# Four local changes to the order of a three-block sequence kernel: split remainders, moved taps, a later norm sum, and a norm by columns

### What does this kernel compute?

```python
def rms_norm(x, g):                                   # first norm, and with 1e-6 the last one
    y = x * lax.rsqrt(jnp.mean(x * x, axis=-1, keepdims=True) + NORM_EPS)
    return y * g
def swiglu(x, w_gate, w_up, w_down):                  # first feed-forward
    return (jax.nn.silu(x @ w_gate) * (x @ w_up)) @ w_down
# block 1: feed-forward, then RWKV-7 time mix and sliding-window attention, feed-forward
# block 2: gated recurrence and spatial gating, MLP
# block 3: layer 0 = S5 and SSD mixers on h @ w_in (the SSD input passes a 4-tap causal
#          convolution), layer 1 = retention, then the final rms_norm
def third_block(x, ...):
    ...
    h = h + y.astype(h.dtype)
    return rmsnorm_3(h, final_norm_w)
```

### What was edited?

GpSimd subtracts each weight slot in two instructions of half the width, and reports after the second. The SSD convolution's taps of block 16 run on VectorE after the last low parts of the gate product's input instead of before them. The first norm's sum over partitions is issued after the second weight slot of the product, instead of after the first. The remainder of the time mix output product's first slot moves from the end of the first stage to the next stage, where it stands, with the one after it, behind the attention's scaling. The last norm sums squares to one column per 128 tokens (tokens on partitions), takes reciprocal and root on 128 x 4 values, spreads them by four diagonal matrices and four matmuls with ones into a PSUM bank, and the final scaling reads that bank. An extra one-column ScalarE copy stands at the head of its list in the first stage.

```diff
--- before.py
+++ after.py
@@ -424,9 +424,11 @@
 
     def rest_slot(self, pool, s, r, ahead, width):
 
-        raw, rest, hi = (m[:, n, 0:width] for m, n in ((self.weight_ring, r), (self.r.weight_ring, r), (self.r.weight_hi, ahead)))
         pool.wait_ge(self.weights_rounded, s + 1)
-        self.nc.gpsimd.tensor_tensor(rest, raw, hi, ALU.subtract).then_inc(self.weights_split, 1)
+        for at in (slice(0, width // 2), slice(width // 2, width)):
+            raw, rest, hi = (m[:, n, at] for m, n in ((self.weight_ring, r), (self.r.weight_ring, r), (self.r.weight_hi, ahead)))
+            ins = self.nc.gpsimd.tensor_tensor(rest, raw, hi, ALU.subtract)
+        ins.then_inc(self.weights_split, 1)
 
     def round_parts(self, act, g, op, read=None):
 
@@ -581,11 +583,11 @@
             self.one_load(sp, s, s % RING, self.width_of(s), s - RING + 1, flow.source(s))
             yield s
 
-    def flow_rests(self, pool, product):
+    def flow_rests(self, pool, product, ahead=1):
 
         if product.first == 0:
             self.rest_slot(pool, 0, 0, 0, self.width_of(0))
-        for s in range(product.first + 1, min(product.end + 1, self.n_slots)):
+        for s in range(product.first + 1, min(product.end + ahead, self.n_slots)):
             self.rest_slot(pool, s, s % RING, s % AHEAD, self.width_of(s))
             yield s - product.first - 1
 
@@ -852,6 +854,47 @@
         self.core.nc.scalar.activation(self.rstd, self.rstd, ACT.Sqrt).then_inc(self.ready, 1)
 
 
+class Columns:
+
+
+
+
+
+    def __init__(self, core, name, cols, diagonal, bank, wide, eps):
+        self.core, self.cols, self.diagonal, self.wide, self.eps = core, cols, diagonal, wide, eps
+        self.n = len(diagonal)
+        self.sums = core.acc[:, bank, 0:self.n]
+        self.rows = [core.acc[:, bank + 1 + i // 4, (i % 4) * P:(i % 4 + 1) * P] for i in range(self.n)]
+        self.summed, self.step, self.inv, self.spread, self.ready = (core.sem(f"{name}_{n}") for n in ("summed", "step", "inv", "spread", "ready"))
+
+    def pe_add(self, pe, squares, at, first, last):
+        for n in range(NCH):
+            ins = pe.matmul(self.sums[:, at + n:at + n + 1], squares[:, n * P:(n + 1) * P], self.core.ones[:, 0:1],
+                            start=first and n == 0, stop=last and n == NCH - 1, skip_group_check=True)
+        if last:
+            ins.then_inc(self.summed, 1)
+
+    def dve_inverse(self, dve):
+        v = self.core.nc.vector
+        mine = Steps(dve, self.step)
+        dve.wait_ge(self.summed, 1)
+        mine.then(v.tensor_scalar(self.cols, self.sums, 1.0 / self.wide, self.eps, ALU.mult, ALU.add))
+        v.reciprocal(self.cols, self.cols).then_inc(self.inv, 1)
+
+    def act_diagonal(self, act):
+        s = self.core.nc.scalar
+        act.wait_ge(self.inv, 1)
+        s.activation(self.cols, self.cols, ACT.Sqrt).then_inc(self.spread, 1)
+        act.wait_ge(self.spread, 1)
+        for i, to in enumerate(self.diagonal):
+            s.activation(to, self.core.eye[:, :], ACT.Copy, scale=self.cols[:, i:i + 1]).then_inc(self.spread, 1)
+
+    def pe_rows(self, pe):
+        for i, (to, row) in enumerate(zip(self.diagonal, self.rows)):
+            pe.wait_ge(self.spread, i + 2)
+            pe.matmul(row, self.core.ones[:, :], to, start=True, stop=True).then_inc(self.ready, 1)
+
+
 class Twice:
 
 
@@ -946,6 +989,7 @@
 
         core, v, pr = self.core, self.core.nc.vector, self.product
         chunks = [b * self.mb + m for m in range(self.mb)]
+        added = [c for c in chunks if c < self.norm.adds]
         of = lambda c: self.squares[c % len(self.squares)]
         dve.wait_ge(core.products_done, pr.done(b))
         for m, c in enumerate(chunks):
@@ -956,7 +1000,7 @@
         if self.following is not None:
             for c in chunks:
                 core.split_lo(dve, self.following, c)
-        for c in chunks:
+        for c in added:
             dve.wait_ge(self.squared, c + 1)
             if c:
                 dve.wait_ge(self.norm.added, len(self.totals) * c)
@@ -1569,7 +1613,7 @@
 
             steps = side()
             for product in flow.products:
-                for at in core.flow_rests(pool, product):
+                for at in core.flow_rests(pool, product, 0 if product is mix else 1):
                     if product is up and at == 1:
                         rows.pool_zero(pool)
                     if product is mix and at in MIX_POOL_AT:
@@ -1629,7 +1673,7 @@
             steps = side()
             for product, norm in ((up, norm1), (down, None), (mix, norm2)):
                 for at in core.flow_products(pe, product):
-                    if at == 0 and norm is not None:
+                    if at == (1 if product is up else 0) and norm is not None:
                         norm.pe_sum(pe)
                     if product is up:
                         rows.pe_slot(pe, at)
@@ -1695,6 +1739,7 @@
                 exps(3)
                 yield
 
+            nc.scalar.activation(core.small[:, 255:256], core.ones[:, 0:1], ACT.Copy)
             act.wait_ge(core.vec_loaded, 16)
             for k in range(DC):
                 act.wait_ge(core.x_loaded[k // 2], 16)
@@ -2272,7 +2317,6 @@
                 nc.gpsimd.tensor_tensor(duo(RW_ATN, d), duo(RW_AT, d), rep(C(f"level{level}")), ALU.mult).then_inc(q["atn"], 1)
             if n == 0:
                 att.pool_queries(pool)
-                next(rests(pool))
             elif n >= 2:
                 att.pool_scale(pool, n - 2)
         att.pool_scale(pool, 3)
@@ -2285,6 +2329,9 @@
             pool.wait_ge(core.input_rounded, out1.split(k))
             nc.gpsimd.tensor_tensor(out1.op.lo(k), out1.op.x(k), out1.op.hi(k), ALU.subtract).then_inc(core.input_split, 1)
 
+        s = out1.first
+        core.rest_slot(pool, s, s % RING, s % AHEAD, core.width_of(s))
+        next(rests(pool))
         for k in range(PAIRS, DC):
             low(k)
         next(rests(pool))
@@ -3799,7 +3846,7 @@
             self.dve_evict(dve, at // 2)
         if at in (5, 9, 10):
             next(self.dt, None)
-        if at % 2 == 0 and AB_X < at // 2 <= AB_X + 5:
+        if at % 2 == 0 and AB_X < at // 2 <= AB_X + 4:
             self.dve_taps(dve, at // 2 - 1)
         for _ in range(SCAN_AT.get(at, 0)):
             next(self.scan, None)
@@ -3882,9 +3929,11 @@
     flow = Flow(core, ab.product, glu, to_a, to_b, heads, last)
     gate_part = GluPart(core, "glu", glu, to_a)
     norm = Deferred(core, "ret", p[:, 24, :], 1e-6)
-    final = Deferred(core, "final", p[:, 24, :], 1e-6)
+    final = Columns(core, "final", small[:, 56:60], [p[:, 27, n * P:(n + 1) * P] for n in range(NCH)], 4, D, 1e-6)
+    final.total, final.added, final.adds = p[:, 24, :], core.sem("final_added"), 0
     first_part = ResidualPart(core, "ab_out", to_b, 1.0, norm, heads, [p[:, 25 + n, :] for n in range(2)])
     last_part = ResidualPart(core, "ret_out", last, 1.0, final, None, [p[:, 25 + n, :] for n in range(2)])
+    final.adds = DC - 2
 
     names = ("step", "columns", "scales", "rotated", "scores", "st", "kd", "o", "su", "state", "var", "std", "normed", "ot", "copied", "silu", "gated")
     q = {s: core.sem(f"rt_{s}") for s in names}
@@ -4009,9 +4058,14 @@
                     back(i - 1)
                 if 0 <= i < N:
                     mixed(i) if odd else keyed(i)
-            for _ in core.flow_products(pe, last):
-                pass
-            final.pe_sum(pe)
+            for at in core.flow_products(pe, last):
+                if at == last.n - 2:
+                    pe.wait_ge(final.added, DC - 2)
+                    final.pe_add(pe, final.total, 0, True, False)
+            for n in range(2):
+                pe.wait_ge(last_part.squared, DC - 1 + n)
+                final.pe_add(pe, last_part.squares[n], 0, False, n == 1)
+            final.pe_rows(pe)
 
         @block.scalar
         def _(act):
@@ -4118,7 +4172,7 @@
             split(heads.blocks - RET_GATES - 1)
             for at in core.flow_rounds(act, last):
                 last_part.act_slot(act, at)
-            final.act_root(act)
+            final.act_diagonal(act)
 
         @block.vector
         def _(dve):
@@ -4202,6 +4256,7 @@
                 ab.dve_slot(dve, at, glu)
             for k in range(4, DC):
                 core.split_lo(dve, glu, k)
+            ab.dve_taps(dve, AB_X + 4)
             ab.dve_taps(dve, AB_X + 5)
             gate_part.dve_block(dve, 0)
             ssd.dve_inputs(dve, 0)
@@ -4269,9 +4324,9 @@
             for b in range(last.blocks):
                 last_part.dve_block(dve, b)
             final.dve_inverse(dve)
-            dve.wait_ge(final.ready, 1)
+            dve.wait_ge(final.ready, NCH)
             for c in range(DC):
-                v.scalar_tensor_tensor(out=x[:, c, :], in0=x[:, c, :], scalar=core.vcol("final_norm_w", c), in1=final.rstd, op0=ALU.mult, op1=ALU.mult)
```

(1 more changed line is left out.)

### What does the profiler show before the change?

The page is one execution under the profiler, slowest core; times in us unless marked ns, Lnnn a source line. Parts: engine busy times, 40 slices in busy tenths (PEclk is TensorE's granted clock), DMA queues, the critical chain, the costliest instruction groups (busy, mean ns, idle before and its releaser), DMA issues. The chain is left out here.

```text
span 2816.3 us, 39094 instructions
## 1 busy us (share of the span) xinstructions
PE 2735.2 (97%) x16698; PEld 2235.5 (79%) x16698; DVE 1417.0 (50%) x1707; ACT 1003.1 (36%) x1386; POOL 1174.5 (42%) x511
## 2 busy tenths in 40 slices
PE   7999999889999999999999999999999999999997
PEld 6888887778888888777888888878887778888785
DVE  5864238775485436766515433126578645233422
ACT  4233234253333322446413433223326633222541
POOL 3444443643444444564444444444234324333342
PEclk9999999999999999999999999999999999999998
DMA  5644232101333322222223333335656212222232
GB/s 195 184 132 144 93 102 75 47 4 47 132 124 123 103 100 90 82 83 90 92 90 96 98 97 98 97 95 177 199 131 187 94 53 90 75 68 68 69 97 74
DMA packets 115213, 288.37 MB, mean 102 GB/s; under 512 B 34832, under 2 KB 46032, under 8 KB 114384
## 3 DMA queue, kind: packets, MB, share of 16 engines
q1 hardware_dynamic: 115040, 285.87, 32.2%
HBM read 261.94 MB, written 26.25 MB: 102 GB/s over the span
## 5 line engine op out<-in xcount | busy, mean ns | idle before, releaser
L429 POOL TENSOR_TENSOR weight_ring_r<-weight_ring,weight_hi_r 128x1024 fp32r<-128x1024 f32 (+2 forms) x412 | 1051.1, 2552 | 1519.4 <-ACT weight_hi_r L422 1514.5
L422 ACT ACTIVATE weight_hi_r<-weight_ring 128x1024 fp32r<-128x1024 f32 (+2 forms) x412 | 448.1, 1088 | 1466.1 <-PE acc L632 1093.7
L626 PE MATMUL acc<-p_r,weight_hi_r 128*128 128x512 f32 x1712 | 672.2, 393 | 13.9 <-ACT weight_hi_r L422 11.4
L627 PE MATMUL acc<-scr_r,weight_hi_r 128*128 128x512 f32 x1120 | 438.0, 391 | 0.0
L632 PE MATMUL acc<-p_r,weight_ring_r 128*128 128x512 f32 x1712 | 420.6, 389 | 0.0
L627 PE MATMUL acc<-p_r,weight_hi_r 128*128 128x512 f32 x1008 | 392.2, 389 | 0.0
L626 PEld LDWEIGHTS acc<-p_r,weight_hi_r 128*128 128x128 f32 x1712 | 322.4, 188 | 84.1 <-ACT weight_hi_r L422 11.9
L632 PEld LDWEIGHTS acc<-p_r,weight_ring_r 128*128 128x128 f32 x1712 | 321.4, 188 | 66.7
L627 PEld LDWEIGHTS acc<-scr_r,weight_hi_r 128*128 128x128 f32 x1120 | 211.5, 189 | 45.6 <-issue 2.6
L626 PE MATMUL acc<-scr_r,weight_hi_r 128*128 128x512 f32 x544 | 219.9, 404 | 3.1 <-ACT weight_hi_r L422 2.6
L627 PEld LDWEIGHTS acc<-p_r,weight_hi_r 128*128 128x128 f32 x1008 | 189.3, 188 | 39.1
(11 more groups left out here) (555 smaller groups left out, 3945.8 us busy)
## 6 DMA issues: line engine op xcount, KB each, us to landing
weight_ring<-in_weights SPq DMA_DIRECT2D x372, 512.0 KB, 3.5
weight_ring<-in_weights SPq DMA_DIRECT2D x32, 704.0 KB, 4.0
weight_ring<-in_weights SPq DMA_DIRECT2D x8, 640.0 KB, 3.9
s_inner<-p SPq DMA_DIRECT2D x16, 256.0 KB, 4.4
s_outer<-p SPq DMA_DIRECT2D x16, 256.0 KB, 2.8
s_inputs<-p SPq DMA_DIRECT2D x16, 256.0 KB, 2.6
p<-s_inputs SPq DMA_DIRECT2D x8, 512.0 KB, 5.4
p<-s_inner SPq DMA_DIRECT2D x8, 512.0 KB, 9.2
```

Source lines behind the costliest of these rows:

```text
L422: self.nc.scalar.activation(self.r.weight_hi[:, ahead, 0:width], self.weight_ring[:, r, 0:width], ACT.Copy)\
L429: self.nc.gpsimd.tensor_tensor(rest, raw, hi, ALU.subtract).then_inc(self.weights_split, 1)
L626: pe.matmul(product.out(b, m), hi, op.hi(kx), start=sub == 0 and k == 0, stop=False)
L627: pe.matmul(product.out(b, m), hi, op.lo(kx), start=False, stop=False)
```

### How fast was the old version?

| what | value |
|---|---|
| time, median of 3 runs | 2819.14 us (2818.08 to 2820.24) |
| the profiled execution's own time | 2818.07 us |
| its span | 2816.3 us |
| TensorE matmul busy | 2735.2 us (97%) |
| VectorE busy | 1417.0 us (50%) |
| GpSimd busy | 1174.5 us (42%), of it remainders of weights 1051.1 us in 412 instructions |
| ScalarE busy | 1003.1 us (36%) |
| granted TensorE clock, mean | 0.99 of full speed |

### Did it help?

New time over old: 0.9927, so faster.

The kernel takes 2799.35 us (median of 4 runs, 2795.78 to 2801.97), against 2819.69 us for the kernel before in the same comparison (4 runs, 2818.08 to 2823.57): a ratio of 0.9927, 95% interval 0.9915 to 0.9938, so 20.3 us less. The profiled execution after took 2801.97 us, the longest of its four; it lies 16.1 us of span ahead of the profiled one before.

A forecast was written before the change was run, and what follows sets the result against it. TensorE, busy 97% of the span, was taken as the bound. The terms 5.3 + 1.8 + 2.4 + 4.7 + 2.0 = 16.2 us, rounded down to 15 since gaps tend to reopen, gave 2804 us, range 2798 to 2812.

The forecast's parts named there:

- two largest terms: 5.3 us for block 16's taps behind the gate product's low parts, and 4.7 us for the chain behind the last matmul.
- Halves: GpSimd's weight remainders in two pieces let waiting VectorE instructions in sooner, shortening TensorE's remaining waits for VectorE: 2 us in all.
- Moved taps: At the gate product's entry, block 16's taps go behind the last low parts, so TensorE no longer stands for them: 5.3 us.
- the reader of the taps comes some 5 us later: At the gate product, the Silu that reads block 16's taps comes some 5 us after they end in the kernel before.
- Last norm by columns: Behind the last matmul, the 2.09 us sum and 3.36 us reciprocal go; scaling starts near 2798.9 instead of 2803.8: 4.7 us.
- the 0.2 us that the forecast took off for reading PSUM: At the final scaling, reading the factor from PSUM costs 0.2 us, taken off the last norm's gain to leave 4.7 us.
- First norm's sum a slot later: The first norm's sum waits 1.8 us for its last addition; a piece later the additions are long done: 1.8 us.
- Moved remainder: At the first feed-forward stage's end, one 2.38 us remainder moves to the next stage, where GpSimd has free time: 2.4 us.
- The risk that the prediction named: 412 more GpSimd instructions bring the weights' low halves late for TensorE; 0.05 us a piece gives 2825 us; slower, chance 0.03.

### Why was the prediction right in its time and wrong in its parts?

**The outcome.** The change made the kernel 20.3 us faster (2819.69 to 2799.35 us). The main cause is that GpSimd subtracts each weight slot in two instructions. Put alone into the kernel before, this took it to 2804.81 us (0.9953); taken alone out of the changed kernel, it left 2814.34 us (0.9975 where the full change has 0.9927). Both say 13 to 14 us, by their intervals some 9 to 18 us. That the two agree so closely is in part chance, as the halves alone bring a loss at the first norm that the full change does not have (below). I had forecast 2804 us, in a range of 2798 to 2812, which holds the measured time; but the sum behind it put 2 us on this part, and its two largest terms brought almost nothing. Errors on both sides cancelled, so that the time was hit is luck.

**Halves, forecast 2 us, measured 13 to 14 us.** The step that failed was to price them by TensorE's remaining waits for VectorE, at 1 to 2 us each and 2 us in all. The mechanism was named rightly, a VectorE instruction waits for the GpSimd instruction that is running, but its sum along a chain was left out, and so was the clock behind a wait. In the state scan VectorE runs one instruction after the other; an instruction with two inputs in SBUF took 0.63 us in the clear and up to 2.38 us when it met a remainder of 2.40 us, and at most 1.63 us with halves of 1.30 us. TensorE stood 2.41 us at the end of that chain, and soon after its granted clock was 0.50 for 6.7 us; with halves it did not stand and had 1.00. That one place gave 5.6 us in each of the six profiled kernels with split remainders and none in the one with whole remainders. The RWKV and attention stage (2.5 to 4.9 us with split remainders, 0.4 us without) and the sums of block 2 (2.4 to 6.1 us against -2.9 us) gave the most of the rest; there only the difference by stretch is shown, from single executions, and not the chain behind it.

The Trainium skill, SBUF — State Buffer, section "Who interferes with whom", says that a VectorE instruction with two SBUF inputs contends with a GpSimd instruction that reads SBUF, and that one with at most one SBUF input, outside the two-port modes, does not. The trace agrees: the scan's instruction with two SBUF inputs reached 2382 ns, its neighbour with one input in PSUM stayed between 620 and 689 ns. The same page of the Trainium skill, section "SBUF: two separate sides", says that the side which starts first gets the shared port pair for its whole instruction and that the other is blocked. The longest times of that scan instruction agree with it: 2.38, 1.63 and 1.16 us with whole, halved and quartered remainders.

**Moved taps, forecast 5.3 us, measured about zero.** The forecast was that, with the SSD taps behind the low parts of the gate product's input, TensorE would no longer stand for these. Its wait fell from 5.3 to 0.9 us, and the second slot of the gate product started 20.6 us ahead of the kernel before, 7.0 us more than a slot earlier. Four slots on it was 13.9 us. The step that failed was the sentence that the reader of the taps comes some 5 us later: it took the Silu for the only reader. The broadcast of the next chunk's sums waits for the same taps (14.0 us in the DMA queue); GpSimd's mask waits for the broadcast (10.28 us), a remainder stands behind the mask in GpSimd's order, and TensorE waited 5.8 us for that remainder. With the taps alone put back the kernel took 2795.81 us, not slower. With GpSimd's mask moved one weight slot later the 5.8 us wait did not occur and the stretch kept 5.3 us of its gain, which shows the cause in the trace; the timed runs, 2793.29 us with a spread of 13 us, do not decide it.

**Last norm by columns, forecast 4.7 us, measured 0.8 us and not resolved.** With the norm alone put back the kernel took 2802.17 us (0.9930 against 0.9927). The step that failed: the new chain was to be held by ScalarE's table load and then to take 1.7 us for the root, four diagonals and four matmuls, with the new sums at nothing. The chain of waits after has, behind the last product:

```profile
2780.18 0.64 ACT p L979
2780.82 0.04 issue
2780.86 3.59 PE acc L872 x16
...
2784.54 0.17 DVE small L881
...
2784.74 0.19 DVE small L882
...
2784.95 0.21 ACT small L887
...
2785.19 0.41 ACT p L890
...
2785.65 2.09 PE acc L895 x8
...
2787.76 0.75 DVE x L4329
```

The reciprocal did fall, from 3.36 us to 0.19 us. But the sums into columns, eight in the program and 16 in the trace, took 3.59 us, to 2784.45 us, 1.8 us past the end of the table load, and from the root to the last matmul it took 2.8 us and not 1.7 us. Each sum moves one column and loads 128 x 128 squares as weights, 333 ns a load there against 187 ns at full clock; the granted clock over these sums was 0.50, after TensorE had stood for the residual and the squares. Eight more of these among the last weight slots took 0.95 us. From TensorE's last product to the end of the scaling the chain is 14.3 us against 15.9 us. Part of that is the clock of this one execution: with the taps put back the same 16 sums ran at full clock and took 1.96 us, and from the last weight slot's rounding to the end that kernel gained 2.4 us instead of 0.7 us. No run prices the 0.2 us that the forecast took off for reading PSUM; the eight final scalings took 5.36 us with the factor in PSUM and 5.39 us before.

**First norm's sum a slot later, forecast 1.8 us.** Right for the kernel before: 2.1 us were gained between ScalarE's rounding of the third weight slot and of the sixth, the same with whole remainders. What the forecast did not have is that it matters more with the halves: with the halves alone TensorE waits 5.0 us there (1.8 us before), its clock falls behind the wait (0.74 over 13 us), and the stretch loses 6.0 us instead of gaining 2.1 us. That is 8.1 us between two profiled executions, more than the whole 5.5 us by which the full change is ahead of the halves alone; elsewhere, as in the sums of block 2, the execution with the halves alone was the faster one.

**Moved remainder, forecast 2.4 us.** At its own place it gave less: TensorE's wait at the end of the first feed-forward stage fell from 4.1 to 2.6 us in every kernel that moves a remainder of the next product out of that stage, also in the one with whole remainders, and 1.5 us were gained by the next weight slot that ScalarE rounds. With the halves alone, the remainder left in its place, the wait was 2.9 us and the gain 1.2 us, so with halves the move adds some 0.3 us. The step that failed was to take the whole 2.38 us instruction off the wait. With whole remainders the gain did not last: through RWKV and attention as a whole that kernel gained 0.4 us, with a granted clock of 0.54 for 3.3 us near the end of the stretch. The move was not run by itself.

**The risk that the prediction named**, that more GpSimd instructions bring the low halves of the weights late, did not come to anything that the time shows: with each remainder in four pieces GpSimd's remainders took 1403.8 us instead of 1181.4 us and the time was the same (0.9927). In the trace it shows in small: TensorE waited 3.0 us for remainders around the start of block 2 with four pieces, 0.7 us with two, 0.5 us before. The 5.8 us wait behind the mask is a low half that came late too, but by the order of GpSimd's list and not by the number of pieces: with whole remainders and all else changed it was 5.5 us.

### What carries over to other kernels?

Where VectorE and GpSimd read SBUF side by side, look at the spread of one VectorE instruction, not at its mean: a longest time near its own plus GpSimd's says that it stands, and cutting GpSimd's instruction shortens it without touching VectorE, most along a serial chain with a reader at its end. Before a step is moved behind another, list every reader of what it makes, DMA queues and in-order neighbours too. Price a tiny matmul that loads new weights by a measured one of its kind and by the clock granted at that point, not by its columns.

### What did the runs show of the hardware that was not expected?

A one-column fp32 matmul that loads 128 x 128 weights cost 0.12 us a record at full clock (8 in 0.95 us, 16 in 1.96 us) and 0.22 us at a granted clock of 0.50 (16 in 3.59 us); the program's one matmul is two records in the trace. A TensorE wait of 2.41 us in the middle of a dense stretch cost 5.6 us in all; the rest is, by estimate, the 6.7 us at a granted clock of 0.50 that followed. Splitting the remainders in two cost GpSimd 12% of busy time in all (1051.1 to 1181.4 us), and in four 34% (1403.8 us); by the median instruction it is 8% (2.40 us to twice 1.295 us) and 23% (four times 0.739 us).
